# Attention products of an encoder block in three groups, with another order of transfers and of the first blocks

**Trace summary.** One profiled execution on the slowest core, in us unless ns is written; L12 is line 12 of the kernel. 1 busy time (PEld: TensorE's weight loads), 2 busy tenths in 40 slices (PEclk: granted clock), 3 DMA queues, 4 the chain that ended last, 5 costly groups with the idle time before them and its releaser, 6 DMA issues.

```text
span 376.4 us, 6068 instructions; the slowest of 8 cores (374.1 to 376.4 us)
## 1 busy us (share of the span) xinstructions
PE 366.3 (97%) x2369; PEld 328.5 (87%) x2369; DVE 269.8 (72%) x407; ACT 211.6 (56%) x366; POOL 25.4 (7%) x37
## 2 busy tenths in 40 slices
PE   7999999999999999999999999999999999999992
PEld 5999999999999999998888888888888888888881
DVE  2985689988897756999978864578436774388652
ACT  4872796577656653525665944466345653465431
POOL 0050000100200002560000000000000000000000
PEclk9999999999999999999999999999999999999998
DMA  7989666565434464455686666456664557555502
GB/s 194 323 247 270 216 202 199 194 204 155 140 106 163 131 205 137 144 165 167 185 263 178 195 233 200 151 167 192 248 189 149 172 178 270 167 166 171 167 2 111
DMA packets 19500, 68.85 MB, mean 183 GB/s; under 512 B 2256, under 2 KB 2384, under 8 KB 19472
## 3 DMA queue, kind: packets, MB, share of 16 engines
q1 hardware_dynamic: 19008, 67.51, 56.6%
q0 software_dynamic: 320, 0.69, 0.7%
q10 hardware_dynamic: 144, 0.26, 0.2%
HBM read 66.72 MB, written 1.05 MB: 180 GB/s over the span
## 4 chain that ended last, share of the span: by engine, by line
PE 80%; DMA 7%; DVE 4%; issue 3%; POOL 2%; ACT 1%; SPq 1%; POOLq 0%; DVEq 0%; ACTq 0%
PE PS L464 20%; PE PS L465 10%; PE PS L234 8%; PE PS L537 7%; PE PS L536 7%; PE PS L538 7%; PE PS L235 7%; PE PS L236 7%; DMA RAW<-weights 7%; DVE W_lo L809 2%; PE PS L277 1%; SPq L204 1%; POOL z_raw L1276 1%; DVE z_raw L1135 1%; POOL z_raw L1274 1%
## 5 line engine op out<-in xcount | busy, mean ns | idle before, releaser
L809 DVE TENSOR_TENSOR W_lo<-RAW,W_hi 128x1024 fp32r<-128x1024 f32 x116 | 144.7, 1248 | 39.6 <-ACT W_hi L564 39.2
L564 ACT ACTIVATE W_hi<-RAW 128x1024 fp32r<-128x1024 f32 x116 | 122.1, 1055 | 79.7 <-PE PS L538 41.1
L464 PE MATMUL PS<-H,W_hi 128*128 128x512 f32 x256 | 90.7, 399 | 0.0
L465 PE MATMUL PS<-H,W_lo 128*128 128x256 f32 x256 | 71.9, 281 | 0.0
L234 PE MATMUL PS<-H,W_hi 128*128 128x256 f32 (+1 forms) x240 | 69.9, 291 | 0.1
L235 PE MATMUL PS<-H,W_hi 128*128 128x256 f32 (+1 forms) x240 | 68.1, 284 | 0.0
L236 PE MATMUL PS<-H,W_lo 128*128 128x256 f32 (+1 forms) x240 | 68.1, 284 | 0.0
L464 PEld LDWEIGHTS PS<-H,W_hi 128*128 128x128 f32 x256 | 48.1, 188 | 11.9
L234 PEld LDWEIGHTS PS<-H,W_hi 128*128 128x128 f32 x240 | 45.9, 191 | 3.1 <-issue 2.3
L465 PEld LDWEIGHTS PS<-H,W_lo 128*128 128x128 f32 x256 | 48.4, 189 | 0.1
L235 PEld LDWEIGHTS PS<-H,W_hi 128*128 128x128 f32 x240 | 45.9, 191 | 0.0
(11 more groups left out here) (188 smaller groups left out, 608.4 us busy)
## 6 DMA issues: line engine op xcount, KB each, us to landing
RAW<-weights SPq DMA_DIRECT2D x116, 512.0 KB, 3.7
XW<-xw SPq DMA_DIRECT2D x7, 416.0 KB, 9.1
mem_x<-memT SPq DMA_DIRECT2D x2, 512.0 KB, 11.4
yT<-G SPq DMA_DIRECT2D x3, 256.0 KB, 2.4
C<-small SPq DMA_DIRECT2D x1, 640.0 KB, 5.2
XW<-XW POOLq DMA_DIRECT2D x4, 128.0 KB, 9.9
mem_x<-gfin SPq DMA_DIRECT2D x1, 512.0 KB, 6.5
XW<-xw SPq DMA_DIRECT2D x1, 448.0 KB, 4.0
```

The source lines that it names most:

```text
L464: pe.matmul(out, wh, src[:, k, :, :].rearrange("p v t -> p (v t)"), start=start, stop=False)
L465: return pe.matmul(out[:, 0:T], wl, src[:, k, 0, :], start=False, stop=stop)
L564: act.activation(W_hi[s % W_SLOTS][:], RAW[s % RAW_SLOTS][:], ACT.Copy).then_inc(sig["w_hi"], 1)
L809: dve.tensor_tensor(lo[:], raw, f32(hi[:]), ALU.subtract).then_inc(sig["w_lo"], 1)
```

**Old kernel.**

- runs, us: 378.55 median, 377.61 to 394.63 of 3
- span of the profiled execution, slowest core: 376.4 us (cores 374.1 to 376.4)
- TensorE, mean granted clock on the dies: 0.996 and 0.997
- PE (matmul) busy: 366.3 us, 97%
- DVE, ACT, POOL busy: 72%, 56%, 7%

**Reference program.**

```python
h = rms_norm(x, attn_norm_g)
q_a, k_a, v_a, z_b, q_m = split(h @ w_in)           # 512, 128, 128, 512, 256 columns
o_a = swa_sink_attention(rope(q_a), rope(k_a), v_a, sinks)   # 8 heads, 2 kv heads, window of 2 chunks of 64
o_b = spatial_gating(gelu(z_b), ...)                 # u * (W_s layer_norm(v) + b) in blocks of 128
k_m, v_m = split(rms_norm(mem, mem_norm_g) @ w_mem_kv)
o_m = memory_cross_attention(q_m, k_m, v_m)          # 4 heads, 256 keys
gates = sigmoid(h @ w_gate + b_gate)                 # 3 x 1024
merged = gates[0] * (o_a @ wb[:512]) + gates[1] * (o_b @ wb[512:768]) + gates[2] * (o_m @ wb[768:])
x = x + merged @ w_out
x = x + square(relu(rms_norm(x, ffn_norm_g) @ w_ff1)) @ w_ff2
return rms_norm(x, final_norm_g)
```

**Change tried.**

- **Attention in groups.** The scores of all four chunks stand in one stop before gate strip 4, into PSUM banks 2 to 5 (`scores` is now a pair of 1024 columns each); maximum, exponentials, normalisation and transposes work on two chunks at a time; the transposes go back into the same banks and are copied to two tiles (`turned_to`: `probsT` and `z_raw`). The memory's scores for both blocks stand before strip 13 together with all chunk values, the memory's values before strip 20 together with the gating. Small statistics get their own columns (`st` grows from 66 to 126).
- **Moved between engines and slots.** The first step of gelu's argument and the eviction of the memory's values go from DVE to ACT; the layer norm takes two operations per tile where it took three; the memory's folds, statistic and spread stand earlier, in the memory strips and in gate slots 0 to 3.
- **Transfers.** SP issues loads 10 and 11 before the memory's first half, load 12 between the halves and 13 behind them; POOL's transfers for `q_rot` wait for strip 11's low part.
- **By parts.** `first_strips` and strip 4 run all high x high products first, then high x low, then low x high, with a wait ahead of each part alone.
- **x's norms.** DVE's `rows_of` for x stands before the splits of strips 7 and 8, not between them.

Cut to its core:

```diff
-            for s in range(6, 10):
+            for s in range(6, 12):
                 load(s)
             for j in range(2):
                 ...
-                load(10 + j)
-            for s in range(12, FF0 + 4):
+                load(12 + j)
+            for s in range(14, FF0 + 4):
 # first_strips
-                    pe.wait_ge(sig["half_lo"], k + 1)
-                    pe.wait_ge(sig["h_ready"], k + 1)
-                    for i in range(TOGETHER):
-                        ...
+                    for part, (w_of, x_of) in enumerate(((W_hi, H_hi), (W_hi, H_lo), (W_lo, H_hi))):
+                        if part == 0:
+                            pe.wait_ge(sig["half_hi"], k + 1)
+                        elif part == 1:
+                            pe.wait_ge(sig["h_ready"], k + 1)
+                        else:
+                            pe.wait_ge(sig["half_lo"], k + 1)
+                        for i in range(TOGETHER):
+                            ...
+            def strip_by_parts(s, out, src, pitch, first, width):
+                for part, (w_of, x_of) in enumerate(((W_hi, src[0]), (W_hi, src[1]), (W_lo, src[0]))):
+                    pe.wait_ge(sig["w_lo" if part == 2 else "w_hi"], s - HALVED + 1)
+                    for k in range(KC):
+                        ...
             def proj(s):
+                if s == Q_S:
+                    strip_by_parts(s, bank(4, T), H_both, TH, HALO, T)
+                    return
 # PE, ahead of gate strip g
+                if g == 1:
                     pe.wait_ge(sig["mem_sum"], 3)
                     token_stat(mem_sq, bank(7), (0, P), sig["mem_stat"])
+                if g == 3:
                     ...
                     spread(mem_rows, bank(7), (0, P), sig["mem_spread"])
+                if g == 4:
+                    swa_scores()
+                for two in range(2):
+                    if g == 9 + 2 * two:
+                        swa_turn(two)
+                if g == 13:
+                    mem_scores()
+                    swa_pv()
+                for t in range(NT):
+                    if g == 17 + t:
+                        mem_turn(t)
+                if g == 20:
+                    sgu()
+                    mem_pv()
 # DVE
+            rows_of(x_rows, ST_RSTD, 3, sig["x_rstd"], sig["x_rows_ready"])
-            for s in range(7, V_S + LO_AHEAD):
+            for s in range(7, V_S + LO_AHEAD + 1):
                 split_lo(s)
-            rows_of(x_rows, ST_RSTD, 3, sig["x_rstd"], sig["x_rows_ready"])
-            split_lo(V_S + LO_AHEAD)
 # DVE, gate slot g
+                for two in range(2):
+                    if g == 4 + two:
+                        swa_head(two)
+                    if g == 6 + 2 * two:
+                        swa_tail(two)
 # POOL
             pool.wait_ge(sig["act_evicted"], 5)
+            pool.wait_ge(sig["w_lo"], 11 - HALVED + 1)
             swap_halves(q_rot, q_raw, sig["q_swapped"])
```

More of the change, by code:

```diff
@@ L341, in _ @@
                 strip(MEM0 + 2 + j, bank(6, MEM, j * MEM), M_both, MEM, 0, MEM)
[L343 to L357, removed]
-                last.then_inc(sig["turned"], 1)
[L360 to L369, removed]
+            def swa_scores():
+                pe.wait_ge(sig["k_ready"], 1)
+                pe.wait_ge(sig["q_ready"], 1)
+                pe.wait_ge(sig["values_ready"], MT)
+                for two in range(2):
+                    for n in (2 * two, 2 * two + 1):
+                        for pair in range(2):
+                            for kv in range(2):
+                                rows = slice(CH * kv, CH * kv + CH)
+                                q = q_rope[rows, n, pair * P:(pair + 1) * P]
+                                o = 512 * kv + 256 * (n % 2) + P * pair
+                                last = pe.matmul(scores[two][:, o:o + P], q, k_rot[rows, n * CH:n * CH + P], start=True, stop=True)
+                    last.then_inc(sig["scored"], 1)
@@ new lines, in swa_turn @@
+            def swa_turn(two):
+                pe.wait_ge(sig["p_ready"], two + 1)
+                for n in range(2):
+                    for kv in range(2):
+                        for pair in range(2):
+                            o = 512 * kv + 256 * n + P * pair
+                            last = turn(scores[two][:, 512 * n + 256 * kv + P * pair:512 * n + 256 * kv + P * pair + P],
+                                        probs[two][:, o:o + P])
+                last.then_inc(sig["turned"], 1)
@@ L381, in sgu, with mem_scores @@
                 last.then_inc(sig["sgu_mixed"], 1)
[L383 to L391, removed]
+            def mem_scores():
+                pe.wait_ge(sig["act_evicted"], 7)
+                pe.wait_ge(sig["probsT_copied"], 2)
+                pe.wait_ge(sig["keys_ready"], 2)
+                for t in range(NT):
+                    for h in range(4):
+                        rows, o = slice(CH * (h % 2), CH * (h % 2) + CH), place(h) * MEM
+                        last = pe.matmul(scores[t][:, o:o + MEM], qm[rows, (h // 2) * T + t * P:(h // 2) * T + (t + 1) * P],
+                                         KM[rows, (h // 2) * MEM:(h // 2 + 1) * MEM], start=True, stop=True)
+                    last.then_inc(sig["scored"], 1)
@@ L701, in sgu_o, with mem_o @@
+            def mem_o():
+                act.wait_ge(sig["pv_done"], 3)
+                for t in range(NT):
+                    act.activation(head_major(O_hi, 6, 2, t * P, P), bank(7, 256, 256 * t).rearrange("p (s c) -> p s c", c=P),
+                                   ACT.Copy).then_inc(sig["o_hi"], 1)
             def sgu_o():
```

394 lines of the change are left out of this document (199 added, 195 removed).

**After the run.** Faster: a run takes 0.9% less time than it did.

| | before | after |
|---|---|---|
| median of the runs, us | 378.38 | 374.28 |
| ratio after to before | | 0.991, 95% interval 0.988 to 0.993 |
| span of the profiled (slowest) core, us | 376.4 | 371.7 |
| span, mean of the eight cores, us | 375.4 | 371.2 |

In some runs of the kernel before and of the experiments part of the cores (in the first run with a late statistic all of them) showed a mean granted clock of mostly 0.92 in place of 0.99 to 1.00; such runs are left out of the comparisons, and where a profile has such cores the text names the others and uses them alone.

What follows compares the result with a forecast made beforehand. It took the kernel as one queue of TensorE matmuls, shortened only where PE stands still or does something other than strips. Gains of 1.03 + 0.39 + 1.5 = 2.9 us from 378.55 gave 375.6 us, range 374.3 to 377.7.

Steps and rivals of the forecast that it cites:

- First blocks and Q_S by parts: First eight blocks and strip 4: starting on high halves alone makes strip 5 start 1.03 us earlier, bounds 0.75 to 1.05.
- from there blocks follow back to back at about 1.52 us: First blocks after block 1: 12 products each without holes, provided high halves come in time, so PE keeps 0.74 us.
- x's norms sooner: DVE's copy of x's inverse norms before strip 7's split: earns nothing itself, keeps 0.5 us of the earlier start.
- Transfers: Loads 10 and 11 before the memory tokens: the wait at the first memory strip goes, 0.39 us, bounds -1.0 to 0.39.
- Attention in groups: Stops between gate strips, 16 to 9: cheaper turns 0.54 and fewer stops 0.95 give 1.5 us, bounds 1.1 to 1.85.
- Scores keep their price, 0.65 for eight: Chunk scores in the gate stage: grouping leaves their cost at 0.65 us for eight, so no gain from them.
- What hides the rest: DVE and ACT in the gate slots: moved work stays hidden under PE, earns nothing; splits keep about 2 us in hand.
- Grouping does nothing: Rival, gate stops: joined kinds pay the same switches inside a stop, 1.5 falls to 0.2, time 376.9; chance 0.07.
- Part of the gain is waited away: Rival: strips PE reaches sooner find a transfer or engine late, 1.2 us lost, time 376.8; chance 0.21.
- The memory tokens are starved: Rival, before gate strip 1: late tokens make PE wait for the memory statistic, slower than before; chance 0.05.
- The clock: Rival, before block 1: the wait drops the granted clock to its lower level, costing 10 us, 385.7; chance 0.01.

**Why the prediction was right and wrong.**

*First blocks and Q_S by parts* (1.03, bounds 0.75 to 1.05): the mechanism held, the size was 0.7. Block 1 at 8.61 was forecast at 8.55, and the hole before strip 4 is gone. The step that failed is "from there blocks follow back to back at about 1.52 us". On core 3 the starts of blocks 1 to 4 stand 1.78, 1.64 and 1.61 us apart, because ACT's high halves of blocks 2 and 3 end at 10.33 and 11.98, each after a wait for its transfer, and TensorE takes them at 10.39 and 12.03. That gives back 0.47, of which 0.10 was lost on core 6 of the kernel before too. The other half of the sum was one core's: the 0.29 before strip 4 is core 6, and on the mean of the cores this hole was 0.14. On the mean, block 1 starts 0.71 sooner (9.00 to 8.29), the last product of the blocks 0.58 and strip 4 0.71. I had compared the last high half alone with the time at which it is wanted; TensorE, freed from the low half, ran into the transfers of the second and third block.

*x's norms sooner* (nothing itself, "keeps 0.5 us"): wrong in its second half. The old place cost nothing either, by the kernel that has the copy there.

*Transfers* (0.39, bounds -1.0 to 0.39): the price was foreseen and the gain was not. The flight of the memory's second half was right: issued at 28.45, landed at about 39.6, forecast at 39.6 with the old flight. The chain behind it took 19.2 us to the last sum of squares, against 17.9 by my terms, so that only about 0.4 us of slack was left before the statistic in place of 1.4. A landing at 41.25 made core 0 of the kernel with split stops wait 1.37 us, so the bound of 41.0 for a landing that costs nothing was about 1 us too late (39.6 and 0.4 of slack give 40.0). One run of the changed kernel, 376.69 us, has a single core 3 us longer than the rest at a clock of 0.990, as cores with such a wait and a fallen clock have; no trace of that run exists, so its cause is not shown. The 0.39 was real only for three cores: the hole of the earlier trace rows is 0.18 to 0.39 on cores 2, 5 and 6 of the kernel before and absent on the others, so the mean gains about 0.1 from it, and the new waits for x's norms on two cores take that back.

What the step missed is the dependence of one part on another. I asked whether the new order would make the statistic late, and not whether the old one would under the new schedule. It does, because strip 11 then lands 5 us later and holds the memory tokens behind it on ACT: up to 1.4 us of wait and 1.5 of lower clock, so the order is worth about 2 us beside the groups. The Trainium skill (the page DMA: Bandwidth & Descriptors, section "Issuing engines are not separate DMA queues") says that transfers of all queues run on the same 16 engines and interleave, and by it the prediction put the gain of this part at zero, against its own 0.39. The trace agrees with the rule, as strip 11 takes 4.8 us from issue to landing ahead of the memory tokens (core 3 after) and 11.4 behind them and beside the swap (core 2 with the old order). The gain of zero was wrong: the order decided which strip was late, and that was worth 2 us.

*Attention in groups* (1.5, bounds 1.1 to 1.85): the forecast's largest error, 3.4 measured on the mean. The turns gave their 0.54, though not as cheaper transposes: these stand 0.109 apart in runs of 4, 8 and 16 alike, and what went is 0.09 at each of four changes from transposes to scores, while the rest moved into the strip behind the run. The ends of stops gave 1.1 on this pair of cores beside the wait of 0.17, against 0.95. The step that failed is "Scores keep their price, 0.65 for eight". I read 0.65 as eight products of 0.08; it is one run of about 0.2 and eight of 0.055. With 4 runs joined into one this gives 0.6 for the scores, and likewise 0.34 for the chunk values and 0.55 for the memory's products and gating. The kernel before has scores only in runs of eight, and its merged rows do not tell the two parts apart; the single starts in its trace do (0.112 from pair to pair, about 0.1 more at either end). I had not read them, and had put the whole at no gain.

*What hides the rest* held: TensorE waits for no low part in the gate stage of the changed kernel. Its waits on core 3, all of them (before the warming products, before block 1, in the feed-forward stage):

```profile
PE PS L335 <- POOL z_y L1294: 1.1, 1, 1.1
PE PS L309 <- ACT W_hi L616: 0.7, 1, 0.7
PE PS L497 <- DVE W_lo L868: 0.4, 1, 0.4
```

*The rivals.* "Grouping does nothing" is refuted by the kernel with the old groups. "Part of the gain is waited away" happened to 0.35 us of the start, and was more than paid for by the runs. "The memory tokens are starved" did not happen with the new order; the wait it names, the statistic before gate strip 1, is what the old order does to the new groups, by a late strip 11. "The clock" did not happen where I put it: 0.70 us before block 1 left the granted clock full. It did happen elsewhere, with waits of 1.3 to 2.5 us in the experiments with late statistics, and there it cost another 1.2 to 1.5 us. The Trainium skill (TensorE: Matmul & The Clock Gate, Part 1) says that an idle array is put to 1.2 GHz; the stretches at 0.54 to 0.61 agree, and core 6, with the same wait and full clock, shows that not every such wait brings it.

The time 375.6 was nearer than its terms, and that is luck: 0.35 too much at the start and 0.39 at the memory strip stand against 1.9 too little in the attention, 2.9 - 0.74 + 1.9 = 4.1.

**What to carry to other kernels.**

Price a short run of products as a run: find its length in two places or read its single starts, and separate what each product adds from what stays, before saying what joining runs can save. When a part of a change moves a step to an earlier place, ask of every other part whether it feeds that step; two parts that each earn a little alone may need each other. When a wait is taken away, check the next several inputs of the freed engine, not only the last.

**What was not expected of the hardware.**

- A run of scores (64 rows, 128 columns, between full strips) takes about 0.21 us and 0.055 for each product: 0.65, 1.09 and 1.99 for 8, 16 and 32. Transposes of 128 by 128 have no such part: 0.79 for 8, 1.66 for 16. In these traces the price goes with a change of the weights' tile (128*128 to 64*128 or 128*64 and back); no run tries that alone.
- A wait of 1.28 to 1.43 us of TensorE in the middle of dense work was followed on four cores by products at the lower clock level (about 1.5 us lost), and on three others, at 1.37 to 1.43, by none; nor was one of 2.04 us.
- The memory statistic's four products take 0.36 with no wait, in either kernel. Where DVE's sum of squares ended only 0.05 us ahead of them (core 6 before), they took 0.47 and started 0.15 late.
